# Working a prompt head and a decoded sequence in one step, in the attention of both layers

### Which function is being tuned?

```python
# layer 0, eight heads of 128: prompt, and eight sequences with 1024 rows of cache
dq, dk = rope(rmsnorm(dq)) * scale, rope(rmsnorm(dk))
for window, dil in ((128, 1), (512, 4), (2048, 16)):      # dilated_attention
    s = einsum('nthd,ntkhd->nthk', q, kx[:, idx])
    p, m, l = masked_softmax(s, valid)
    ...
dil_o = sum over patterns of softmax(lse) * (p @ v)
# layer 1, eight query heads in two groups of keys: nsa_attention
p_c = masked_softmax(q @ kc)                              # compressed blocks of 64
s_s, s_w = q @ ks, q @ kw                                 # selected blocks, window of 512
o = g[..., 0:1] * o_c + g[..., 1:2] * o_s + g[..., 2:3] * o_w
# both: y = concat(o, other mixer) @ w_out
```

### What does the change do?

The prompt's head s and the decoded sequence s form step s, in both layers, unrolled in Python where there were loops. On TensorE a step is: transposes of head s, the transposed output of sequence s-1, transposes of sequence s, scores of head s+1 and of sequence s+1, outputs of head s and of sequence s. Scores of the next sequence now wait until the transposed probabilities of this one are copied out of PSUM (`dil_pt`, `nsd_pt`), since both use the same banks. The copies of queries, keys' queries and values into the arena before a head (`a_q`, `a_v`, `n_q`) are gone: TensorE reads them where they are. The rows of the new values (`VN`) are made by eight matmuls at the start. GpSimd starts the write of `dil_kv`, the read of `x` and the read of `mem_x` only when six sequences are done, the write first.

```diff
-        (d_qb, d_sm, d_p, d_pt, d_o) = carve([H * QT, NKN, NKN, 6 * P, 2 * P], 0)
+        (d_qb, d_sm, d_p, d_pt, d_o, h_vr) = carve([H * QT, NKN, NKN, 6 * P, 2 * P, 512], 2496)
...
+        def head_exponentials(act, h):
+            act.wait_ge(sem("head_sc"), h + 1)
+            act.activation(h_vr[:, h % 2 * 256:h % 2 * 256 + 256], PS[:, 0, 0:256], ACT.Copy)
+            act.wait_ge(sem("head_nm"), h + 1)
+            for q in range(2):
+                ins = act.activation(a_p[:, q * TP:(q + 1) * TP], a_sm[:, q * TP:(q + 1) * TP], ACT.Exp, bias=a_nm[:, q:q + 1], accum_out=a_l[:, q:q + 1])
+            ins.then_inc(sem("head_exp"), 1)
+        def head_rows_of(act, h):
+            act.wait_ge(sem("head_turned"), h + 1)
+            act.activation(a_pt, PS[:, 1, 0:512], ACT.Copy).then_inc(sem("head_pt"), 1)
+        def head_scores(pe, h):
+            if h:
+                pe.wait_ge(sem("head_pt"), h)
+            for q in range(2):
+                pe.matmul(PS[:, 2, q * TP:(q + 1) * TP], BIG[:, DQ + h, q * P:(q + 1) * P], BIG[:, DK + h, 0:TP], start=True, stop=True)
+            for k in range(2):
+                mm = pe.transpose(PS[:, 0, k * P:(k + 1) * P], BIG[:, DV + h, k * P:(k + 1) * P], IDENT)
+            mm.then_inc(sem("head_sc"), 1)
+        def head_turned(pe, h):
+            pe.wait_ge(sem("head_p"), h + 1)
+            for k in range(2):
+                for q in range(2):
+                    mm = pe.transpose(PS[:, 1, k * TP + q * P:k * TP + (q + 1) * P], a_p[:, q * TP + k * P:q * TP + (k + 1) * P], IDENT)
+            mm.then_inc(sem("head_turned"), 1)
+        def head_outputs(pe, h):
+            pe.wait_ge(sem("head_pt"), h + 1)
+            if h:
+                pe.wait_ge(sem("head_done"), h)
+            for k in range(2):
+                mm = pe.matmul(PS[:, 7, 0:TP], h_vr[:, h % 2 * 256 + k * P:h % 2 * 256 + (k + 1) * P], a_pt[:, k * TP:(k + 1) * TP], start=(k == 0), stop=(k == 1))
+            mm.then_inc(sem("head_o"), 1)
+        def head_maxima(dve, chain, h):
+            dve.wait_ge(sem("head_sc"), h + 1)
+            chain(dve.tensor_tensor(a_sm, PS[:, 2, 0:512], EVT[:, D_B:D_B + 512], ALU.add))
+            chain(dve.tensor_reduce(a_mx, a_sm.rearrange("p (q k) -> p q k", q=2), AXX, ALU.max))
+            dve.tensor_scalar(a_nm, a_mx, -1.0, None, ALU.mult).then_inc(sem("head_nm"), 1)
+        def head_probabilities(dve, chain, h):
+            dve.wait_ge(sem("head_exp"), h + 1)
+            chain(dve.reciprocal(a_r, a_l))
+            for q in range(2):
+                ins = dve.tensor_scalar(a_p[:, q * TP:(q + 1) * TP], a_p[:, q * TP:(q + 1) * TP], a_r[:, q:q + 1], None, ALU.mult)
+            ins.then_inc(sem("head_p"), 1)
+        def head_output(dve, h):
+            dve.wait_ge(sem("head_o"), h + 1)
+            dve.tensor_copy(HT[:, H + h, 0:TP], PS[:, 7, 0:TP]).then_inc(sem("head_done"), 1)
+        def dil_act(act):
+            def exponentials(b):
                 act.wait_ge(sem("dil_nm"), b + 1)
                 act.activation(d_p[:, 0:NKD + NS], d_sm[:, 0:NKD + NS], ACT.Exp, bias=t_nm, accum_out=t_l).then_inc(sem("dil_exp"), 1)
+
...
+            act.wait_ge(sem("dil_new"), 1)
+            act.activation(VN[0:NS, :], PS[0:NS, 6:8, :].rearrange("p a c -> p (a c)"), ACT.Copy)
+            head_exponentials(act, 0)
+            exponentials(0)
+            for s in range(NB):
+                head_rows_of(act, s)
+                if s + 1 < NB:
+                    head_exponentials(act, s + 1)
+                    exponentials(s + 1)
 
...
             def scores(b):
                 seg = ev.dil_seg
                 pe.wait_ge(sem("dil_q"), b + 1)
+                if b:
+                    pe.wait_ge(sem("dil_pt"), b)
                 for x in range(2):
                     for j in range(4):
                         h = 2 * j + x
-                        pe.matmul(PS[quarter(j), 6, 0:NS], d_qb[:, h * QT:(h + 1) * QT], BIG[:, DK + h, TP:T], start=(x == 0), stop=(x == 1))
+                        pe.matmul(PS[quarter(j), 5, KEYS:KEYS + NS], d_qb[:, h * QT:(h + 1) * QT], BIG[:, DK + h, TP:T], start=(x == 0), stop=(x == 1))
...
-                    mm = pe.transpose(PS[:, 7 if i < 4 else 2, (i % 4) * P:(i % 4 + 1) * P], d_p[:, i * P:(i + 1) * P], IDENT)
+                    mm = pe.transpose(PS[:, 4, i * P:(i + 1) * P] if i < 4 else PS[:, 5, (i - 2) * P:(i - 1) * P], d_p[:, i * P:(i + 1) * P], IDENT)
                 mm.then_inc(sem("dil_turned"), 1)
             def outputs(b):
                 pe.wait_ge(sem("dil_pt"), b + 1)
+                if b:
+                    pe.wait_ge(sem("dil_done"), b)
...
+            for h in range(H):
+                mm = pe.matmul(PS[0:NS, 6 + h // 4, h % 4 * P:(h % 4 + 1) * P], BIG[:, DV + h, TP:T], IDENT, start=True, stop=True)
+            mm.then_inc(sem("dil_new"), 1)
+            head_scores(pe, 0)
             scores(0)
-            turned(0)
-            scores(1)
-            outputs(0)
-            with pe.Fori(0, NB - 2) as b:
-                turned(b + 1)
-                scores(b + 2)
-                back(b)
-                outputs(b + 1)
-            turned(NB - 1)
-            back(NB - 2)
-            outputs(NB - 1)
+            for s in range(NB):
+                head_turned(pe, s)
+                if s:
+                    back(s - 1)
+                turned(s)
+                if s + 1 < NB:
+                    head_scores(pe, s + 1)
+                    scores(s + 1)
+                head_outputs(pe, s)
+                outputs(s)
             back(NB - 1)
 
...
+            scored = [ev.dil_seg.used(3, b) for b in range(NB)]
+            queries(0)
+            head_maxima(dve, chain, 0)
+            biased(0, scored[0])
+            exponents(0)
+            queries(1)
+            head_probabilities(dve, chain, 0)
+            for s in range(NB):
+                if s:
+                    output(s - 1)
+                rows_of(s)
+                if s + 1 < NB:
+                    head_maxima(dve, chain, s + 1)
+                    biased(s + 1, scored[s + 1])
+                    exponents(s + 1)
+                if s + 2 < NB:
+                    queries(s + 2)
+                head_output(dve, s)
+                if s + 1 < NB:
+                    head_probabilities(dve, chain, s + 1)
+                divided(s)
...
+        def nsp_exponentials(act, h):
+            act.wait_ge(sem("head_nm"), H + h + 1)
+            for k, c in enumerate(n_parts):
+                ins = act.activation(n_p[:, c], n_sm[:, c], ACT.Exp, bias=n_nm[:, k:k + 1], accum_out=n_l[:, k:k + 1])
+            ins.then_inc(sem("head_exp"), 1)
+        def nsp_rows_of(act, h):
+            act.wait_ge(sem("head_turned"), H + h + 1)
+            act.activation(n_pt[:, 0:1024], PS[:, 2:4, :].rearrange("p a c -> p (a c)"), ACT.Copy)
+            act.activation(n_pt[0:NBP, 1024:1280], PS[0:NBP, 0, 0:256], ACT.Copy).then_inc(sem("head_pt"), 1)
+        def nsp_scores(pe, h):
+            g = h // (H // G)
+            pe.wait_ge(sem("head_pt"), H + h)
+            for q in range(2):
+                qs = BIG[:, NQ + h, q * P:(q + 1) * P]
+                pe.matmul(PS[:, 2, q * TP:(q + 1) * TP], qs, BIG[:, KSL + g, 0:TP], start=True, stop=True)
+                pe.matmul(PS[:, 3, q * TP:(q + 1) * TP], qs, BIG[:, KWN + g, 0:TP], start=True, stop=True)
+                mm = pe.matmul(PS[:, 0, q * NBP:(q + 1) * NBP], qs, n_kc[:, g * NBP:(g + 1) * NBP], start=True, stop=True)
+            mm.then_inc(sem("head_sc"), 1)
+        def nsp_turned(pe, h):
+            pe.wait_ge(sem("head_p"), H + h + 1)
+            for b in range(2):
+                for k in range(2):
+                    for q in range(2):
+                        pe.transpose(PS[:, 2 + b, k * TP + q * P:k * TP + (q + 1) * P], n_p[:, n_parts[2 * b + q]][:, k * P:(k + 1) * P], IDENT)
+            for q in range(2):
+                mm = pe.matmul(PS[0:NBP, 0, q * P:(q + 1) * P], n_p[:, n_parts[4 + q]], IDENT, start=True, stop=True)
+            mm.then_inc(sem("head_turned"), 1)
+        def nsp_outputs(pe, h):
+            g = h // (H // G)
+            pe.wait_ge(sem("head_pt"), H + h + 1)
+            pe.wait_ge(sem("head_done"), H + h)
+            for b in range(2):
+                for k in range(2):
+                    pe.matmul(PS[:, 7, 0:TP], n_v[:, 2 * b + g, k * P:(k + 1) * P], n_pt[:, b * 512 + k * TP:b * 512 + (k + 1) * TP],
+                              start=(b == 0 and k == 0), stop=False)
+            pe.matmul(PS[:, 7, 0:TP], n_vc[0:NBP, g * P:(g + 1) * P], n_pt[0:NBP, 1024:1280], start=False, stop=True).then_inc(sem("head_o"), 1)
+        def nsp_maxima(dve, chain, h):
+            dve.wait_ge(sem("head_sc"), H + h + 1)
+            dve.tensor_tensor(n_sm[:, 0:512], PS[:, 2, 0:512], ODT[:, N_B:N_B + 512], ALU.add)
+            dve.tensor_tensor(n_sm[:, 512:1024], PS[:, 3, 0:512], ODT[:, N_B:N_B + 512], ALU.add)
```

(201 more changed lines are left out.)

11 lines of the change are left out of this document (4 added, 7 removed).

### What did one profiled run look like?

One profiled execution on the slowest core, in us unless ns is written; L12 is line 12 of the kernel. 1 busy time (PEld: TensorE's weight loads), 2 busy tenths in 40 slices (PEclk: granted clock), 3 DMA queues, 4 the chain that ended last, 5 costly groups with the idle time before them and its releaser, 6 DMA issues.

```text
span 3382.7 us, 61804 instructions
## 1 busy us (share of the span) xinstructions
PE 3109.4 (92%) x23346; PEld 2958.5 (87%) x23346; DVE 1816.1 (54%) x2854; ACT 1432.7 (42%) x2008; POOL 55.9 (2%) x103
## 2 busy tenths in 40 slices
PE   7999987898899999999999996579979999999998
PEld 7999974697799999999999984359969999999998
DVE  5454544455656556565666665345555445454553
ACT  4343762356533333333343663234763333333332
POOL 0000000000000000000001000000000000000000
PEclk9999989998899999999999999779989999999999
DMA  5444447744445555455554441354444444444442
GB/s 225 163 140 156 149 171 289 288 150 178 151 166 191 175 177 195 163 196 174 180 182 151 156 153 63 122 203 149 162 151 172 161 161 161 161 161 161 161 161 102
DMA packets 100119, 569.30 MB, mean 168 GB/s; under 512 B 12099, under 2 KB 13251, under 8 KB 46003
## 3 DMA queue, kind: packets, MB, share of 16 engines
q1 hardware_dynamic: 87698, 520.02, 43.2%
q0 software_dynamic: 8864, 39.00, 3.5%
q10 hardware_dynamic: 3456, 8.91, 0.8%
HBM read 552.12 MB, written 15.76 MB: 168 GB/s over the span
## 4 chain that ended last, share of the span: by engine, by line
PE 87%; DMA 4%; ACT 3%; DVE 3%; issue 2%; SPq 1%; DVEq 0%; ACTq 0%; POOL 0%; POOLq 0%
PE ps L623 27%; PE ps L630 26%; PE ps L624 26%; DMA spare<-in_dil_v 2%; ACT arena L1783 1%; PE ps L1950 1%; PE ps L1043 0%; PE ps L1220 0%; PE ps L1238 0%; DVE x_lo L585 0%; PE ps L1962 0%; PE ps L1981 0%; DMA spare<-in_slc 0%; PE ps L1470 0%; SPq L2138 0%
## 5 line engine op out<-in xcount | busy, mean ns | idle before, releaser
L623 PE MATMUL ps<-x_hi,w_hi 128*128 128x288 f32 (+1 forms) x4560 | 1262.2, 302 | 58.0 <-DVE x_lo L585 30.9
L624 PE MATMUL ps<-x_lo,w_hi 128*128 128x288 f32 (+1 forms) x4560 | 1242.2, 298 | 0.0
L598 ACT ACTIVATE w_hi<-ring 128x1024 fp32r<-128x1024 f32 (+1 forms) x842 | 856.3, 1037 | 878.6 <-PE ps L630 872.0
L606 DVE TENSOR_TENSOR w_lo<-ring,w_hi 128x1024 fp32r<-128x1024 f32 (+1 forms) x842 | 975.0, 1199 | 51.9 <-ACT w_hi L598 51.9
L623 PEld LDWEIGHTS ps<-x_hi,w_hi 128*128 128x128 f32 x4560 | 871.1, 191 | 72.8 <-issue 51.3
L624 PEld LDWEIGHTS ps<-x_lo,w_hi 128*128 128x128 f32 x4560 | 873.8, 192 | 3.3
L630 PE MATMUL ps<-x_hi,w_lo 128*128 128x288 f32 (+1 forms) x4560 | 708.8, 297 | 2.1 <-DVE w_lo L606 2.1
L630 PEld LDWEIGHTS ps<-x_hi,w_lo 128*128 128x128 f32 x4560 | 648.2, 190 | 2.4 <-DVE w_lo L606 2.4
L623 PE MATMUL ps<-hid_hi,w_hi 128*128 128x288 f32 x2048 | 559.2, 298 | 16.0 <-DVE hid_lo L768 16.0
L624 PE MATMUL ps<-hid_lo,w_hi 128*128 128x288 f32 x2048 | 557.0, 298 | 0.0
L623 PEld LDWEIGHTS ps<-hid_hi,w_hi 128*128 128x128 f32 x2048 | 388.1, 190 | 17.8 <-issue 17.8
(11 more groups left out here) (399 smaller groups left out, 2082.6 us busy)
## 6 DMA issues: line engine op xcount, KB each, us to landing
ring<-in_mlp SPq DMA_DIRECT2D x256, 1024.0 KB, 4.8
ring<-in_ev_w_in SPq DMA_DIRECT2D x56, 1024.0 KB, 5.0
ring<-in_od_w_in SPq DMA_DIRECT2D x37, 1024.0 KB, 4.8
ring<-in_w_out SPq DMA_DIRECT2D x32, 1024.0 KB, 4.9
ring<-in_dil_k SPq DMA_DIRECT2D x32, 640.0 KB, 10.9
spare<-in_dil_v SPq DMA_DIRECT2D x32, 640.0 KB, 11.4
ring<-in_mem_w_kv SPq DMA_DIRECT2D x16, 1024.0 KB, 4.8
cmp_pages<-in_cmp POOLq DMA_DIRECT2D x64, 256.0 KB, 2.9
```

Of the source, the lines that this page charges most:

```text
L598: act.activation(WH[:, (w.chunk + c) % CHUNKS, 0:cw], slot(w.seg, j)[:, half * CH:half * CH + cw], ACT.Copy).then_inc(w_hi, 1)
L606: dve.tensor_tensor(WL[:, (w.chunk + c) % CHUNKS, 0:cw], slot(w.seg, j)[:, half * CH:half * CH + cw], WH[:, (w.chunk + c) % CHUNKS, 0:cw]. ...
L623: pe.matmul(bank, h, hi[:, half * kc + k, 0:cols], start=(half == 0 and k == 0), stop=False)
L624: pe.matmul(bank, h, lo[:, half * kc + k, 0:cols], start=False, stop=False)
```

### What were the times without the change?

| | |
|---|---|
| time, median of 3 runs | 3389.63 us |
| the profiled execution's own time, and its span | 3384.35 us, 3382.7 us |
| TensorE busy | 3109.4 us (92%) |
| VectorE, ScalarE busy | 1816.1 us (54%), 1432.7 us (42%) |
| the chain that ended last | TensorE 87%, DMA 4%, ScalarE 3%, VectorE 3% |
| mean DMA rate over the span | 168 GB/s |

### What was predicted before the run?

Both attentions were taken as stretches with no engine full for long; paired, layer 0 is limited by transfers and TensorE, layer 1 by TensorE plus some waiting. 3389.6 - 20 - 72 gives about 3298 us, range 3268 to 3332.

### Did it help?

New time over old: 0.9718, so faster.

The kernel now takes 3290.99 us, the median of four runs (3290.4 to 3291.08), beside 3386.02 us for the kernel before in four runs. The ratio is 0.9718, with a 95% interval from 0.9700 to 0.9735: 95 us less. The forecast was 3298 us, with a range of 3268 to 3332.

The account below looks back on a forecast made before the run.

Parts of the forecast that it names:

- Layer 1 was forecast to give 72 us: Sparse attention of layer 1: 218 us up to its split become 146 us, a gain of 72.
- The step was put at 17 us: Layer 1, paired step: TensorE 7.3 us for a head and 9.5 for a sequence, with some waiting about 17 us.
- Start and end of the stage were put at 10 us: Layer 1: 10 us added to 8 x 17 for the stage's 146 us.
- this waiting: Layer 1: some waiting for the maxima and exponentials, included in a step of about 17 us.
- the transfers have room: Layer 1: its transfers, at 210 GB/s before, have room in the paired steps.
- Layer 0 was forecast to give 20 us: Dilated attention of layer 0: 140 us from 490 us to its split become 120 us, a gain of 20.
- The step was put at 14 us: Layer 0: one paired head and sequence, with one sequence held at a time, should take 14 us.
- two limits of the same size: Layer 0, per step: 12.7 us for a sequence's 5.24 MB at 412 GB/s, 12.6 us of TensorE work.
- The late transfers: Layer 0: three transfers fall on the last two steps and first weights; at most a few us of waiting.
- 8 x 14 and 8 for start and end, 120 us: Layer 0: eight steps of 14 us plus 8 us for start and end make the stage 120 us.
- Waits on copied probabilities, the way to a slower kernel: Both attentions: head and sequence serialized, late write and read delaying the output projection 27.7 us: about 3410 us; slower 0.02.
- The forecast of 92 us: Both attentions: gains of 20 us in layer 0 and 72 us in layer 1, taken from 3389.6 us.

### Why was the prediction right?

**The main cause.** The gain comes from working two chains of waits at the same time. Each of them, alone, leaves its engines idle in turn. With heads and sequences one behind the other, but all else as in the changed kernel, the time was 3459.38 us in place of 3290.99: the pairing is worth 168 us to these steps, 95 us of which are a gain on the kernel before. The other 73 us pay for what the change costs where nothing runs beside it: the next scores wait until this step's probabilities are copied out of the shared PSUM banks (a head of layer 1 alone took 16.9 us, and about 11.5 in the kernel before), and the three transfers no longer run beside the heads.

What unrolled loops and dropped copies of queries and values give by themselves is not shown. The unpaired kernel has both and is 2.15% slower than the one before, so they do not make up for the lost look-ahead. In the trace of the kernel before, TensorE waited 2.6 us for copied queries in layer 1, and for none beside the heads of layer 0. The time in which the chain waited for nothing visible fell from 8.4% of 231.35 us to 3.6% of 165.59 us in layer 1, by 13 us; the loops may have a part in that.

**Layer 1 was forecast to give 72 us and gave 66.** The attention went from 231.35 to 165.59 us. TensorE's idle time in it fell from 87.5 to 37.2 us, and its busy time from 143.9 to 128.4 us, at a mean granted clock of 0.80 in place of 0.77.

The largest saving of busy time, 14.8 us, lies in 96 matmuls that are the same in both kernels, the sequences' queries with 512 keys; what the other groups lost and gained nearly cancels. Here are 64 of them in the windows of the attention, before and after (us, PE and PEld busy; clock and DMA are those of the window), and the clock at one sequence's group, before and after:

```profile
2022.40:2253.75 231.35, 26.51 (x64) 3.23 (x64) 0.77 0.36 125
```

```profile
1993.56:2159.15 165.59, 15.34 (x64) 3.18 (x64) 0.80 0.50 177
```

```profile
2186.20:2188.10 1.90, 1.88 (x5) 0.21 (x5) 0.00 (x0) 0.00 (x0) 0.00 (x0) 0.50 0.98 403
```

```profile
2040.10:2042.10 2.00, 2.00 (x26) 0.56 (x25) 1.84 (x4) 0.00 (x0) 0.00 (x0) 1.00 0.01 5
```

The other 32 went from 11.86 to 8.25 us. In the kernel before, such a group mostly came right after a wait for its keys (here TensorE had been busy 2.00 of the 6.20 us before it), and ran at a granted clock of 0.50, the lower of the two levels; in the changed kernel it follows the head's scores without a pause (TensorE was busy 15.32 of 15.40 us from 2031.6 us on). So some 15 of the 66 us are the same work at a higher clock, got by leaving out the pause before it.

The step was put at 17 us, of which 16.8 were TensorE's own work, somewhat less at a higher clock, and the rest waiting. It measured 18.8 us in the mean: 15.0 of work and 3.8 of waiting. Over eight steps that is 14 us more than forecast. Start and end of the stage were put at 10 us and took about 2, so the stage missed by 6 only; that part is luck. This is the chain of one step (start us, us, what), from the head's transposes to the next head's transposes:

```profile
2030.11 1.42 DVE arena L1898 x6
...
2031.58 1.72 PE ps L1862 x8
...
2041.62 1.22 DVE stats L1882
...
2045.21 1.23 DVE stats L2075
...
2049.25 1.42 DVE arena L1898 x6
...
2050.71 1.97 PE ps L1862 x8
```

TensorE works from 2031.6 to about 2047 us, and VectorE, which starts on the scores at 2040.2 us, takes both maxima before it scales the head's probabilities. TensorE then waits for these scaled probabilities (L1898), 3.79 us in this step, and the view of waits puts down no other wait between the first and the last head's transposes. With one of VectorE's maxima taken twice, 9.0 us of work in eight steps, that wait grew from 33.8 to 42.8 us and the stage became 12.9 us longer, so this order of VectorE's work is on the path. The forecast named this waiting, but took TensorE's work for nearly the whole step; the step is a loop through VectorE. That the transfers have room came true: no wait on them is left, where TensorE lost 17.3 us to them in the kernel before:

```profile
PE ps L1950 <- DMA spare<-in_slc: 9.8, 3, 4.3
PE ps L1950 <- DMA ring<-in_slc: 7.5, 3, 2.9
```

**Layer 0 was forecast to give 20 us and gave 20.6, by two errors that cancel.** The step was put at 14 us, with two limits of the same size, transfers and TensorE, getting in each other's way. It measured 12.7 us, the transfers' time alone. The late transfers were put at a few microseconds at most, and at nothing in the sum, since they would run beside the last two steps. They cost far more: one wait of the values grew from 11.4 to 24.3 us, and with 4.18 MB of the three transfers left out the stage was 9.6 us shorter. So 8 x 14 and 8 for start and end, 120 us, came out as 8 x 12.7, about 10 for the transfers and a rest of about 8, again 120: the mechanism, DMA filled by the overlap, was right, and the size was luck. The sum that works is one of bytes, 47 MB in the stage in both kernels. The DMA's idle share over the stage fell from 0.16 of 140.75 us to 0.02 of 120.11 us, which is from 22.5 to 2.4 us, and that is the gain. Once DMA is full, it matters little when the three transfers run: started at the beginning, they left the stage's end within 3 us, with a wait of 21.9 us in the first steps in place of one of 24.3 us in the last. The full rate was 412 to 415 GB/s where keys and values moved alone. Where the other transfers moved beside them it varied, from 394 GB/s over 21 us with the early start (495 to 516 us) to 430 GB/s over 13 us in the kernel before (from 481 us). The Trainium skill's "DMA: Bandwidth & Descriptors", section "Where 436 GB/s comes from", gives 435 GB/s as the ceiling of the ports that the engines share, and says that the memory's side binds first in such reads, at about 358 GB/s for a core. The first fits these rows, the second does not: with one core at work, reads ran at 413 GB/s for 64 us, and the sums here go by that.

**Waits on copied probabilities, the way to a slower kernel.** The forecast put a kernel whose head and sequence ran one behind the other at 3410 us, with a chance of 0.02 for a slower kernel. That sum is off in itself, since 3389.6 and 27.7 make 3417, and it has no term for the longer steps. The waits are real and dear: 3459 us with heads and sequences one behind the other. In the paired order the other half of the step fills them.

**What is not explained.** Of the 94 us between the two spans, 8.2 lie in the code between the attentions, which was not edited: 1392.7 us before, 1384.5 after. The same code took 1390.8, 1389.6, 1384.3 and 1392.9 us in four variants of the changed kernel: unpaired, with early transfers, with fewer bytes, and with a maximum taken twice. It varies by up to 9 us from one profiled execution to another, and the change gets no credit for it; the gain that the two attentions show is 86 us, 85 without what lies ahead of the first. The forecast of 92 us lies above that, and its closeness to the 95 us of the whole is in part owed to these 8. What makes it vary stays open. In part it is one MLP, 843.8 us from one split to the next in the trace before and 839.5 in the one after, and 843.8 again in the kernel with the doubled maximum.

### What carries over to other kernels?

When two stages are each bound by a chain of waits across engines, lay one step of each on top of the other, and judge the new steps only paired: their shared buffers may make each alone slower. In both stages here the paired step was set by the longest of three sums, each to be written down beforehand: TensorE's work, the bytes over the full rate, and the loop through the engine that serves both chains. Where bytes are the largest, count every transfer that falls into the stage. Moving them from its end to its start changed the stage's end by 3 us, leaving 4.18 MB out by 10; moving them to a stage with idle DMA was not tried. And look at the clock of the work behind each wait: what follows a pause may run at the lower level (0.50 against 1.00 here), so a pause left out can pay twice.

### What was not expected?

- Paired, the dilated steps ran at the transfers' own pace, 12.7 us, though TensorE had 12.6 us of work by the windows of the kernel before, and only one sequence is held at a time. From 506 to 570 us, some five steps, TensorE was busy 54.78 of 64 us at full clock, where the parts add up to 64.
- With heads and sequences one behind the other, a head of layer 1 took 16.9 us through three engines in turn, almost as long as a paired step with a sequence in it (18.8 us).
- An added 1.12 us on VectorE per step of layer 1 cost 1.6 us per step: TensorE's longer idle time went with a lower mean of the granted clock (0.76 against 0.80 of 2.4 GHz, so more time at 1.2 GHz) and with more busy time for the same matmuls (132.1 against 128.4 us).
